# Sixteen u rows ahead, a last query block split by VectorE, and v rows in two rings

## What was changed

The first pair's one-hot products and the positions that they start from are kept in PSUM banks 4 and 5 (TensorE waits for `chosen` before it uses these banks again). GpSimd stops splitting after quarter 83; VectorE splits all of the quarters 84 to 87 (the last block), with dot products between them. The gathers run 16 u rows ahead, not 12, and the dot products 12 ahead, not 8; two groups of Gelu move ahead of the last queries on ScalarE. Of the last twelve v slots every second one goes to the ring of the u rows, and VectorE adds its half one slot behind TensorE, not three.

```diff
-U_AHEAD = 12
+U_AHEAD = 16
-DOTS_AHEAD = 8
+DOTS_AHEAD = 12
-IN_U_RING = range(SLOTS_ALL - 8, SLOTS_ALL - 4)
...
+        def tail_place(k):
+            j = k - BY_VECTOR
+            return j % 2 == 1, j // 2 % G, j // (2 * G)
...
         def v_row(k):
-            return (u_rows if k in IN_U_RING else v_rows)[k % G]
+            if k < BY_VECTOR:
+                return v_rows[k % G]
+            in_u, at_row, turn = tail_place(k)
+            return (u_rows if in_u else v_rows)[at_row]
...
-                elif k in IN_U_RING:
-                    pool.wait_ge(u_used, k + G + G + 1)
+                elif k < BY_VECTOR:
+                    pool.wait_ge(v_used, k + 1)
                 else:
-                    pool.wait_ge(v_used, k + 1 if k < IN_U_RING[-1] else k - G + 1)
-                    if k > IN_U_RING[-1]:
+                    in_u, at_row, turn = tail_place(k)
+                    if turn:
+                        pool.wait_ge(v_used, G + k - 2 * G + 1)
                         pool.wait_ge(v_added, k - 2 * G - BY_VECTOR + 1)
+                    elif in_u:
+                        pool.wait_ge(u_used, SLOTS_ALL + at_row + 1)
+                    else:
+                        pool.wait_ge(v_used, BY_VECTOR + at_row + 1)
...
-            for j in range(RING - 1):
+            for j in range(RING - 2):
                 make_lo((PLE0 - 2) * RING + j, j)
             for k in range(0, 2):
                 gather_u(k)
-            make_lo((PLE0 - 2) * RING + RING - 1, RING - 1)
+            make_lo((PLE0 - 2) * RING + 2, 2)
             for k in range(2, 4):
                 gather_u(k)
-            make_lo((PLE0 - 1) * RING, 0)
-            make_lo((PLE0 - 1) * RING + 1, 1)
-            for k in range(4, 8):
+            make_lo((PLE0 - 2) * RING + 3, 3)
+            for k in range(4, 11):
                 gather_u(k)
             gather_v(0)
-            for k in range(8, 10):
+            for k in range(11, 13):
                 gather_u(k)
             gather_v(1)
-            for k in range(10, U_AHEAD):
+            for k in range(13, U_AHEAD):
                 gather_u(k)
...
+                if m == BLOCKS_WQ - 1:
+                    pe.wait_ge(chosen, 1)
                 if m:
                     scores(m - 1)
...
+            later_pos = [a[:, :, :] for a in pos_f]
+            first_pos = [ps[5][:, e * PAIR_SLOTS:(e + 1) * PAIR_SLOTS].rearrange("p (h k) -> p h k", h=PAIR)
+                         for e in range(2)]
+            first_hot = ps[4][:, :].rearrange("p (h k a) -> p h k a", h=PAIR, k=TOPK)
...
+                hot = first_hot if pair == 0 else later_hot
+                pos_f = first_pos if pair == 0 else later_pos
...
-            for k in range(4):
-                dot_product(k)
-            n = PLE0 * RING - 2
+            n = (PLE0 - 1) * RING
+            dot_product(0)
+            dot_product(1)
             last_lo(n, 0)
             last_lo(n, 1)
+            dot_product(2)
+            dot_product(3)
+            last_lo(n + 1, 0)
+            last_lo(n + 1, 1)
             dot_product(4)
-            last_lo(n + 1, 0)
             dot_product(5)
-            last_lo(n + 1, 1)
+            last_lo(n + 2, 0)
+            last_lo(n + 2, 1)
             dot_product(6)
-            dot_product(7)
+            last_lo(n + 3, 0)
+            last_lo(n + 3, 1)
+            for k in range(7, 10):
+                dot_product(k)
             query_half(BLOCKS_WQ - 1)
+            for k in range(10, DOTS_AHEAD):
+                dot_product(k)
             over_sum(0, 1)
...
-                if k >= BY_VECTOR + 3:
-                    add_row(k - 3)
+                if k > BY_VECTOR:
+                    add_row(k - 1)
```

More of the change, by code:

```diff
@@ L312, in through, with v_sem @@
             return SPLIT + HALVES * RING * (n + 1)
+        def tail_place(k):
+            j = k - BY_VECTOR
+            return j % 2 == 1, j // 2 % G, j // (2 * G)
         def v_row(k):
-            return (u_rows if k in IN_U_RING else v_rows)[k % G]
[L318 to L323, removed]
+            if k < BY_VECTOR:
+                return v_rows[k % G]
+            in_u, at_row, turn = tail_place(k)
+            return (u_rows if in_u else v_rows)[at_row]
+        def v_sem(k):
+            if k < BY_VECTOR:
+                return v_in[k % G], k // G * 16 + 16
+            in_u, at_row, turn = tail_place(k)
+            return (u_in if in_u else v_in)[at_row], ((SLOTS_ALL if in_u else BY_VECTOR) // G + turn) * 16 + 16
         block = ctx.enter_context(nc.Block())
@@ L420, in gather_v @@
                     pool.wait_ge(lo_ready, HALVES * RING + HALVES * (PLE0 * RING - V_AHEAD + k + 1))
-                elif k in IN_U_RING:
-                    pool.wait_ge(u_used, k + G + G + 1)
-                else:
-                    pool.wait_ge(v_used, k + 1 if k < IN_U_RING[-1] else k - G + 1)
-                    if k > IN_U_RING[-1]:
+                elif k < BY_VECTOR:
+                    pool.wait_ge(v_used, k + 1)
+                else:
+                    in_u, at_row, turn = tail_place(k)
+                    if turn:
+                        pool.wait_ge(v_used, G + k - 2 * G + 1)
                         pool.wait_ge(v_added, k - 2 * G - BY_VECTOR + 1)
+                    elif in_u:
+                        pool.wait_ge(u_used, SLOTS_ALL + at_row + 1)
+                    else:
+                        pool.wait_ge(v_used, BY_VECTOR + at_row + 1)
                 pool.sem_inc(passed_p, 1)
@@ L430, in gather_v @@
                     in_offset=bass.IndirectOffsetOnAxis(ap=expert[:, k:k + 1], axis=0),
-                ).then_inc(u_in[k % G] if k in IN_U_RING else v_in[k % G], 16)
+                ).then_inc(v_sem(k)[0], 16)
             with pool.Fori(0, PLE0 - 2) as i:
@@ L741, in _ @@
                     for k in range(BY_VECTOR, SLOTS_ALL):
-                        v_landed(pe, k)
+                        pe.wait_ge(*v_sem(k))
                         pe.wait_ge(diag_ready, k + 1)
@@ L935, in exp_gates, with group @@
                 last.then_inc(gate_exp, 1)
+            def group(g):
+                act.wait_ge(u_used, G + (g + 1) * G)
+                mine = slice(g * G, (g + 1) * G)
+                nc.scalar.activation(act_out[:, mine], dots[:, mine], ACT.Gelu).then_inc(act_ready, 1)
             for m in range(BLOCKS_WQ):
@@ L941, in _ @@
                     exp_gates(0)
+                    for g in range(2):
+                        group(g)
                 queries(m)
@@ L951, in _ @@
                     scores(m)
[L953 to L957, removed]
             def sums_squared(t):
@@ L963, in sums_squared @@
                 mean_root(t, 2)
-            group(0)
-            group(1)
+            for g in range(2, DOTS_AHEAD // G):
+                group(g)
             for k in range(SLOTS_ALL):
@@ L1235, in _ @@
             cand = tmp[:, 0:PAIR * CAND].rearrange("p (h c) -> p h c", h=PAIR)
-            hot = tmp[:, PAIR * CAND:2 * PAIR * CAND].rearrange("p (h k a) -> p h k a", h=PAIR, k=TOPK)
+            later_pos = [a[:, :, :] for a in pos_f]
+            first_pos = [ps[5][:, e * PAIR_SLOTS:(e + 1) * PAIR_SLOTS].rearrange("p (h k) -> p h k", h=PAIR)
+                         for e in range(2)]
+            first_hot = ps[4][:, :].rearrange("p (h k a) -> p h k a", h=PAIR, k=TOPK)
+            later_hot = tmp[:, PAIR * CAND:2 * PAIR * CAND].rearrange("p (h k a) -> p h k a", h=PAIR, k=TOPK)
             def scores_of(pair, a, e):
@@ L1320, in choose @@
                     step.wait()
-                    step.done(v.tensor_copy(pos_f[0][:, :, :], pos_a[:, :, :]))
-                    step.done(v.tensor_copy(pos_f[1][:, :, :], pos_b[:, :, :]))
+                    step.done(v.tensor_copy(pos_f[0], pos_a[:, :, :]))
+                    step.done(v.tensor_copy(pos_f[1], pos_b[:, :, :]))
                 elif part in (13, 16):
                     step.wait()
-                    step.done(v.tensor_tensor(hot, pos_f[e][:, :, :].unsqueeze(3).to_broadcast(wide),
+                    step.done(v.tensor_tensor(hot, pos_f[e].unsqueeze(3).to_broadcast(wide),
                                               iota16[:, :].unsqueeze(1).unsqueeze(1).to_broadcast(wide),
@@ L1375, in add_row @@
                     step.wait()
-                v_landed(dve, k)
+                dve.wait_ge(*v_sem(k))
                 if k == BY_VECTOR:
@@ L1441, in _ @@
                     transposes_lo(2, (k - SLOTS - 20,))
-            for k in range(SLOTS_ALL - 3, SLOTS_ALL):
-                add_row(k)
+            add_row(SLOTS_ALL - 1)
             dve.wait_ge(v_used, G + SLOTS_ALL)
```

## The program it belongs to

```
q = (xn @ wq).reshape(s, 8, 2, 128);  scores = q . sub_keys        # 8 heads, 2 halves, 128 keys
s_top, i_top = top_k(scores, 16)                                   # per half
best_s, pos = top_k(s_top[0][:, None] + s_top[1][None, :], 16)     # among 256 sums
idx = i_top[0][pos // 16] * 128 + i_top[1][pos % 16];  gate = softmax(best_s)
w = gelu(u_tab[idx] . xn) * gate;  out = sum_k w_k * v_tab[idx_k]
```

## The kernel as it stood

| what | value |
| --- | --- |
| median of three runs | 1972.16 us |
| profiled execution: its own time, its span | 1972.09 us, 1970.0 us |
| busy: TensorE, GpSimd, VectorE, ScalarE | 1605.8, 1041.6, 973.3, 340.1 us |
| gathers (software DMA queue) | 536.90 MB, 65.7% of 16 engines' span |
| first gather issued by GpSimd | at 542.60 us |
| third v gather issued by GpSimd | at 587.32 us |
| dot product of the last u row | begins at 1826.15 us |
| last v row landed | at 1851.07 us |

### Profiler output for the unedited kernel

One profiled execution on the slowest core, in us unless ns is written; L12 is line 12 of the kernel. 1 busy time (PEld: TensorE's weight loads), 2 busy tenths in 40 slices (PEclk: granted clock), 3 DMA queues, 4 the chain that ended last, 5 costly groups with the idle time before them and its releaser, 6 DMA issues.

```text
span 1970.0 us, 17545 instructions
## 1 busy us (share of the span) xinstructions
PE 1605.8 (82%) x6223; PEld 967.4 (49%) x6223; DVE 973.3 (49%) x1526; ACT 340.1 (17%) x493; POOL 1041.6 (53%) x730
## 2 busy tenths in 40 slices
PE   7999999998997777777777777877887777777798
PEld 6988899877983222222222232332332222222376
DVE  3021320802587666666666566656555555545512
ACT  4334533344430000000000000110000000000144
POOL 4878587785885333443333443446643434333185
PEclk8999999998999999999999999999999999999899
DMA  8555455554489999999999999999999999999852
GB/s 272 174 166 177 132 194 182 169 171 155 171 304 423 421 422 421 422 421 422 421 421 420 419 421 421 421 421 421 420 422 422 421 422 420 421 422 417 321 184 86
DMA packets 133595, 659.05 MB, mean 335 GB/s; under 512 B 12300, under 2 KB 12580, under 8 KB 66980
## 3 DMA queue, kind: packets, MB, share of 16 engines
q0 software_dynamic: 73728, 536.90, 65.7%
q1 hardware_dynamic: 59668, 120.94, 18.1%
q10 hardware_dynamic: 144, 0.52, 0.1%
HBM read 656.23 MB, written 2.10 MB: 334 GB/s over the span
## 4 chain that ended last, share of the span: by engine, by line
DMA 43%; PE 40%; issue 8%; DVE 6%; POOL 2%; ACT 1%; SPq 1%; DVEq 0%; POOLq 0%
DMA big<-in_peer_u,expert 37%; PE ps L721 9%; PE ps L505 5%; PE ps L509 5%; PE ps L507 5%; DMA big<-in_peer_v,expert 5%; PE ps L518 4%; PE ps L522 4%; PE ps L520 4%; DVE big L1354 3%; POOL big L428 1%; PE ps L758 1%; DVE big L1209 0%; DMA big<-in_peer_keys 0%; SPq L335 0%
## 5 line engine op out<-in xcount | busy, mean ns | idle before, releaser
L1354 DVE CUSTOM_DVE_ANT_0 big<-big,xn 128x2048 f32<-128x2048 f32 x256 | 603.2, 2357 | 506.6 <-DMA big<-in_peer_u,expert 503.4
L428 POOL DMA_INDIRECT big<-in_peer_v,expert x256 | 272.9, 1066 | 631.6 <-PE ps L721 602.8
L721 PE MATMUL ps<-big,mix_consts 128*128 128x512 f32 x976 | 459.2, 616 | 151.7 <-DVE mix_consts L1365 67.7
L721 PEld LDWEIGHTS ps<-big,mix_consts 128*128 128x128 f32 x976 | 180.0, 194 | 428.2 <-issue 198.7
L412 POOL DMA_INDIRECT big<-in_peer_u,expert x256 | 277.0, 1082 | 89.7 <-issue 85.9
L403 POOL TENSOR_TENSOR w_lo<-big,w_hi 128x1024 fp32r<-128x1024 f32 x100 | 240.9, 2415 | 124.8 <-ACT w_hi L818 124.7
L721 PE MATMUL ps<-big,ones 128*128 128x512 f32 x488 | 227.1, 609 | 77.8 <-DVE mix_consts L1365 68.8
L721 PE MATMUL ps<-big,mask 128*128 128x512 f32 x488 | 227.1, 609 | 76.6 <-DVE ones L1365 64.3
L403 POOL TENSOR_TENSOR w_lo<-raw,w_hi 128x1024 fp32r<-128x1024 f32 x104 | 249.1, 2404 | 64.9 <-ACT w_hi L818 64.8
L505 PE MATMUL ps<-xT_hi,w_lo 128*128 128x256 f32 x896 | 256.1, 286 | 4.4 <-DVE xT_lo L1040 2.7
L509 PE MATMUL ps<-xT_hi,w_hi 128*128 128x256 f32 x896 | 255.3, 285 | 0.0
(11 more groups left out here) (198 smaller groups left out, 1064.3 us busy)
## 6 DMA issues: line engine op xcount, KB each, us to landing
raw<-in_w_in SPq DMA_DIRECT2D x28, 1024.0 KB, 5.0
big<-in_w_in SPq DMA_DIRECT2D x28, 1024.0 KB, 5.1
raw<-in_w_out SPq DMA_DIRECT2D x8, 1024.0 KB, 5.0
big<-in_w_out SPq DMA_DIRECT2D x8, 1024.0 KB, 5.0
raw<-in_peer_wq SPq DMA_DIRECT2D x8, 1024.0 KB, 5.1
big<-in_peer_wq SPq DMA_DIRECT2D x8, 1024.0 KB, 5.1
raw<-in_ple_w_gate SPq DMA_DIRECT2D x8, 1024.0 KB, 9.1
big<-in_ple_w_gate SPq DMA_DIRECT2D x8, 1024.0 KB, 5.3
```

The source lines that it names most:

```text
L428: pool.indirect_dma_start(out=v_row(k), out_offset=None, in_=v_tab[:, :], in_offset=bass.IndirectOffsetOnAxis(ap=expert[:, k:k + 1], axis= ...
L721: last_mm = nc.tensor.matmul(ps[4 * t + n][:, :], v_diag[s], v_rows[s][:, n * NB:(n + 1) * NB], start=False, stop=True, skip_group_check=True)
L1354: v.tensor_tensor_reduce(out=u_rows[k % G], in0=u_rows[k % G], in1=xn[:, k // SLOTS, :], scale=1.0, scalar=0.0, op0=ALU.mult, op1=ALU.add, ...
```

## Timing with the edit

Run time stayed within half a per cent, down by 0.33%.

The changed kernel takes 1963.58 us, median of seven runs (1962.50 to 1967.49), beside 1970.65 us for the kernel before (1968.12 to 1972.19, seven runs): a ratio of 0.9967 with a 95% interval of 0.9955 to 0.9978, or about 7 us less. The profiled execution took 1964.47 us.

The account below looks back on a forecast made before the run. DMA was taken as the limit from about 590 us to the gathers' end; of 4.7 + 8.2 + 2.0 = 14.9 us unused before, about 11 would be recovered: 1972.2 - 11 = 1961 us, range 1955.5 to 1968.

Parts of the forecast that it names:

- The early start: First pair's one-hot products in PSUM: four operations end about 8 us sooner, first gathers leave at about 536, not 542.6 us.
- The sum: Windows from 540 to 600 us: about 11 of 14.9 us unused transfer recovered, VectorE's work just fitting before about 583 us.
- The lead of sixteen: Before the third v row may start: sixteen u rows and two v rows keep the queues filled; no separate size given.
- The tail: Behind the last u row: three v rows more, four u slots take them, stays DMA-bound, changes at most 1 us.
- The other side: Late u row or held dot product delays low halves, TensorE ends queries some 10 us later: 1977 us; slower given 0.06.

## Afterwards

### Why the prediction was right in its mechanism and too large in its sum

**The main cause.** The kernel became about 7 us faster because 3.01 MB more were moved in the 80 us ahead of the long stretch in which DMA is the limit (29.05 MB, not 26.04 MB); at that stretch's 421 GB/s this is 7.1 us. About 0.8 us of it was lost again behind the last u row. That fits the traces: from the copy of the first query half, ahead of everything that the change touches, to the copy of the finished tile behind the last v row, 1339.19 us pass, 6.4 us less than before. The prediction named this mechanism, and the time of 1963.58 us lies in its range of 1955.5 to 1968 us. That its 1961 us came as near as 2.6 us is in part luck: it forecast 11 us less than 1972.16 us, and the kernel before took 1970.65 us over seven runs.

**The early start: right.** It said that one-hot products in PSUM end the first choice 8 us sooner and that the first gathers leave at about 536 us. The product fell from 2.78 to 0.70 us, the choice ended 8.2 us sooner and the first gather left at 536.39 us, not 542.60 us. What held the products was GpSimd's subtractions: with the products put back into SBUF in the changed kernel, one took 2.86 us beside a subtraction and the same one 0.69 us while GpSimd was idle. The Trainium skill, "SBUF — State Buffer", section "SBUF: two separate sides", has VectorE and GpSimd share one pair of ports under an exclusive lock, which a VectorE operation with two SBUF inputs needs against a GpSimd operation that reads SBUF. The traces agree: with one input in PSUM the product took 0.70 us beside the same subtractions.

What the prediction did not see is that this step is worth something only with the others. With the products in PSUM alone the kernel took 1973.54 us, slower by 0.16%: GpSimd had its own halves to make before the gathers, and then four of them ran against VectorE's dot products and took 17.00 us, not 9.49 us. In the whole change, with four of GpSimd's halves (two quarters) gone to VectorE, putting the products back into SBUF cost 2.75 us by the medians and 3.0 us in the stretch between the two copies named above.

**The sum: the step that failed.** In the windows from 540 to 600 us the kernel before left 14.9 us of transfer unused, and the prediction let about 11 us of them be recovered, because VectorE's eight halves and twelve dot products "should just fit" before TensorE ends the queries. Ten of the twelve did: the tenth ended at 582.28 us, the query half was copied at 582.32 us, and the twelfth ended at 589.80 us. But fitting a deadline does not fill the queues. The u ring has four slots, and a slot takes its next row only after the dot product of the last one; the same slot took its rows 13.6 and 13.9 us apart, and four slots bring 4 x 1.05 MB in 13.6 us, 308 GB/s. The three windows left 7.9 us unused, and 7.1 us were recovered.

Two limits lie close together in these 13.6 us. VectorE has no idle time in them: four dot products and four halves take 8.8 + 4.8 = 13.6 us. With VectorE's halves cut to 64 columns the slot still took its rows 12.9 us apart: the row landed 9.8 us after its gather, the dot product took 2.3 us, and 0.8 us went by to the next gather. VectorE then waited for DMA ahead of three dot products, 29.20 MB were moved, and the stretch between the copies took 1339.63 us in its trace, no less than the 1339.19 us of the change. The median of that kernel was 1961.05 us, 2.5 us lower with overlapping intervals, so a small gain is not ruled out. With the first twelve dot products cut to 64 columns instead, both limits fall: the slot took its next row after 10.0 us once (and after 13.8 us the next time, behind VectorE's halves), 31.30 MB were moved and the kernel took 1958.73 us. So neither the halves nor the landing alone holds the ring; the dot product is part of both. How much of its share is its 2.3 us, how much the gathers that take GpSimd 1.9 to 3.05 us beside it and 0.94 us alone, and how much the third v row, which could then leave 6.8 us earlier, was not separated.

**The lead of sixteen: most of the gain, but the queues were not full.** The prediction had sixteen u rows and two v rows keep the queues filled until the third v row may start. With the products in PSUM and VectorE splitting the last block, but a lead of twelve and the tail as before, the ratio to the kernel before was 0.9994, its interval holding 1, and 27.07 MB were moved; so the lead carries most of the gain in bytes, given the other parts. But from 560 to 580 us the queues moved 329 GB/s, and from 580 to 600 us 381 GB/s. The lead has a price, too: the third v row left 6 us later than before, behind the last of the sixteen u rows in GpSimd's order, although TensorE ended its queries no later.

**The tail: right in size, wrong in its count and its reason.** The prediction had three v rows more behind the last u row, a tail that stays bound by DMA, and at most 1 us. There are four more (fourteen, not ten), DMA fell to 340 GB/s from 1800 to 1820 us, and the changed tail loses 0.8 us against the tail before with four rows more at DMA's pace. Left as it was, the tail would have lost 2.6 us: with everything but the new places of the last v rows the kernel took 1966.05 us.

**The other side did not come.** It was feared that late u rows would hold up the low halves and with them TensorE, for 1977 us. Within the change TensorE ended the queries 74.4 us behind the first query copy, 75.8 us before. The mechanism is real, though: with the products in PSUM alone, where GpSimd's halves and VectorE's dot products held each other up, TensorE ended the queries 3.9 us later than before and the kernel was slower.

### What to carry to other kernels

To forecast what an earlier start of a stream is worth, divide the bytes in the ring by the round trip of one slot (landing, consumption, issue of the next), or by the time in which the consumer gets through one round if that is longer, and not by the rate of the full queue: four slots at 13.6 us make 308 GB/s where the two rings of eight slots gave 421. Price the parts of a change together: freeing one engine can move the delay elsewhere, as it did when the products went to PSUM alone and GpSimd's four halves took 17.00 us. And when one stream is given a longer lead, look at the end of the loop, where the other stream is left with as many rows more and needs slots for them.

### What the runs showed of the hardware that was not expected

The same four subtractions of GpSimd against the same dot products of VectorE ended in two ways. In the kernel before GpSimd ran all four in 9.49 us while one dot product of VectorE was held for 12.26 us; with the choice ending sooner they seem to have taken turns, GpSimd's four in 17.00 us and three dot products in 4.20, 4.46 and 4.46 us. What decides between the two was not tested.

A gather issued beside a dot product was held until the dot product's end. In the changed kernel the gathers that took GpSimd 2.22 and 3.05 us, from 553.61 and 587.56 us, ended at 555.83 and 590.61 us, each 0.8 us behind the end of the dot product beside it (555.00 and 589.80 us); with no dot product beside it a gather took 0.94 us.
